# Relative-position bias lines: 16 copies in HBM scratch instead of 128, read back by eight transfers of 16 partitions

## The edit

The scratch in HBM holds 16 copies of each head's line (`SKEW = 16`) instead of 128, so the store writes 0.625 MB instead of 5 MB. The skew over 128 partitions is then read by eight transfers, each of 16 partitions, 16 heads and 512 numbers; each starts 16 elements earlier in the lines than the one before. VectorE waits for all eight.

```diff
+SKEW = 16
...
-        line_dram = nc.dram_tensor("line_scratch", (AH, P, LINE), F32).ap()
+        line_dram = nc.dram_tensor("line_scratch", (AH, SKEW, LINE), F32).ap()
...
-            pool.dma_start(line_dram, line[:, :].rearrange("h (o c) -> h o c", o=1).to_broadcast([AH, P, LINE])).then_inc(l_scr, 16)
+            pool.dma_start(line_dram, line[:, :].rearrange("h (o c) -> h o c", o=1).to_broadcast([AH, SKEW, LINE])).then_inc(l_scr, 16)
...
-                lines = bass.AP(tensor=line_dram.tensor, offset=P - 1, ap=[[LINE - 1, P], [P * LINE, AH], [1, TOK]])
-                pool.dma_start(bias_rows[:, :, :], lines).then_inc(t_landed, 16)
+                for p0 in range(0, P, SKEW):
+                    lines = bass.AP(tensor=line_dram.tensor, offset=P - 1 - p0, ap=[[LINE - 1, SKEW], [SKEW * LINE, AH], [1, TOK]])
+                    pool.dma_start(bias_rows[p0:p0 + SKEW, :, :], lines).then_inc(t_landed, 16)
...
-                dve.wait_ge(t_landed, 16)
+                dve.wait_ge(t_landed, 16 * (P // SKEW))
```

## The computation

```python
def t5_bucket(rel):
    max_exact = REL_BUCKETS // 2
    relf = jnp.maximum(rel, 1).astype(jnp.float32)
    large = max_exact + (jnp.log(relf / max_exact) / math.log(REL_MAX_DIST / max_exact)
                         * (REL_BUCKETS - max_exact)).astype(jnp.int32)
    large = jnp.minimum(large, REL_BUCKETS - 1)
    return jnp.where(rel < max_exact, rel, large)
...
        logits = jnp.einsum('bqhc,bqkc->bqhk', qb, kv_sel).astype(jnp.float32) * (DSA_LATENT ** -0.5)
        bias = rel_bias[t5_bucket(jnp.maximum(qpos[None, :, None] - sel, 0))]
        logits = logits + jnp.moveaxis(bias, 3, 2).astype(jnp.float32)
        logits = jnp.where(valid[:, :, None, :], logits, -jnp.inf)
        p = jax.nn.softmax(logits, axis=-1).astype(kv.dtype)
...
    for layer in range(DEPTH):
        h = rmsnorm(x, ffn_norm_g[layer, 0])
        x = x + 0.5 * swiglu(h, ffn_w_gate[layer, 0], ffn_w_up[layer, 0], ffn_w_down[layer, 0])
        h = rmsnorm(x, mix_norm_g[layer])
        ... (the mixer: layer 0 GLA and SSD, layer 1 the sparse attention)
        h = rmsnorm(x, ffn_norm_g[layer, 1])
        x = x + 0.5 * swiglu(h, ffn_w_gate[layer, 1], ffn_w_up[layer, 1], ffn_w_down[layer, 1])
    return rmsnorm(x, final_norm_g)
```

## The kernel as it stood

| | us |
|---|---|
| median of 3 runs | 2284.5 |
| runs | 2277.31, 2481.31, 2284.5 |
| profiled execution (span) | 2277.6 |
| TensorE matmuls busy | 2186.2 (96%) |
| VectorE busy | 1243.8 (55%) |
| ScalarE busy | 726.5 (32%) |
| GpSimd busy | 49.4 (2%) |

### Profiler output for the unedited kernel

One profiled execution on the slowest core, in us unless ns is written; L12 is line 12 of the kernel. 1 busy time (PEld: TensorE's weight loads), 2 busy tenths in 40 slices (PEclk: granted clock), 3 DMA queues, 4 the chain that ended last, 5 costly groups with the idle time before them and its releaser, 6 DMA issues.

```text
span 2277.6 us, 28155 instructions
## 1 busy us (share of the span) xinstructions
PE 2186.2 (96%) x10212; PEld 1790.3 (79%) x10212; DVE 1243.8 (55%) x2008; ACT 726.5 (32%) x998; POOL 49.4 (2%) x87
## 2 busy tenths in 40 slices
PE   6996999999999989999999999999998999999998
PEld 5885888788878778888888888888765778888886
DVE  6532535588547888535446544435558535535345
ACT  3221223433424543222224222223355653222222
POOL 0000000000000000000000000000001210000000
PEclk8998999999999999999999999999887999999999
DMA  4339333331125316333323333333210003333321
GB/s 141 92 105 135 102 101 83 93 83 47 57 73 131 87 53 187 99 102 92 101 84 102 102 92 93 101 98 87 75 58 1 1 23 99 92 94 100 101 82 67
DMA packets 362749, 200.23 MB, mean 88 GB/s; under 512 B 13507, under 2 KB 356678, under 8 KB 362662
## 3 DMA queue, kind: packets, MB, share of 16 engines
q1 hardware_dynamic: 359238, 184.73, 28.3%
q0 software_dynamic: 3424, 14.35, 3.7%
HBM read 191.55 MB, written 7.37 MB: 87 GB/s over the span
## 4 chain that ended last, share of the span: by engine, by line
PE 85%; DVE 9%; DMA 3%; issue 1%; ACT 1%; SPq 1%; DVEq 0%; ACTq 0%
PE ps L1381 24%; PE ps L1382 24%; PE ps L1383 24%; DMA w_raw<-in_ffn_w_gate 2%; PE ps L1754 2%; PE ps L1776 1%; PE ps L1503 1%; DVE index_scores L1273 1%; DVE w_lo L735 1%; PE ps L1400 1%; PE ps L1402 1%; PE ps L1401 1%; PE ps L1745 1%; DVE stat L1256 1%; DVE index_scores L1258 1%
## 5 line engine op out<-in xcount | busy, mean ns | idle before, releaser
L445 ACT ACTIVATE w_hi<-w_raw 128x1024 fp32r<-128x1024 f32 x351 | 371.7, 1060 | 1120.6 <-PE ps L1383 1051.5
L1381 PE MATMUL ps<-h_hi,w_hi 128*128 128x512 f32 x1704 | 669.4, 393 | 21.5 <-DVE silu_gate L854 18.6
L1382 PE MATMUL ps<-h_lo,w_hi 128*128 128x512 f32 x1704 | 665.8, 391 | 0.0
L1383 PE MATMUL ps<-h_hi,w_lo 128*128 128x512 f32 x1704 | 665.6, 391 | 0.0
L735 DVE TENSOR_TENSOR w_lo<-w_raw,w_hi 128x1024 fp32r<-128x1024 f32 x351 | 428.9, 1222 | 338.1 <-ACT w_hi L445 338.0
L1381 PEld LDWEIGHTS ps<-h_hi,w_hi 128*128 128x128 f32 x1704 | 321.7, 189 | 90.2 <-DVE w_lo L735 21.8
L1383 PEld LDWEIGHTS ps<-h_hi,w_lo 128*128 128x128 f32 x1704 | 321.5, 189 | 67.5
L1382 PEld LDWEIGHTS ps<-h_lo,w_hi 128*128 128x128 f32 x1704 | 321.9, 189 | 66.1
L1381 PE MATMUL ps<-act_hi,w_hi 128*128 128x512 f32 x704 | 273.9, 389 | 0.0
L1382 PE MATMUL ps<-act_lo,w_hi 128*128 128x512 f32 x704 | 273.9, 389 | 0.0
L1383 PE MATMUL ps<-act_hi,w_lo 128*128 128x512 f32 x704 | 273.9, 389 | 0.0
(11 more groups left out here) (273 smaller groups left out, 2068.2 us busy)
## 6 DMA issues: line engine op xcount, KB each, us to landing
w_raw<-in_ffn_w_gate SPq DMA_DIRECT2D x88, 512.0 KB, 3.9
w_raw<-in_ffn_w_up SPq DMA_DIRECT2D x88, 512.0 KB, 3.8
w_raw<-in_ffn_w_down SPq DMA_DIRECT2D x64, 512.0 KB, 3.9
w_raw<-in_hy_w_in SPq DMA_DIRECT2D x44, 512.0 KB, 3.8
w_raw<-in_ffn_w_down SPq DMA_DIRECT2D x32, 384.0 KB, 3.5
w_raw<-in_hy_w_out SPq DMA_DIRECT2D x16, 512.0 KB, 4.1
line_scratch<-line POOLq DMA_DIRECT2D x1, 5120.0 KB, 55.0
acum_rows<-acum_scratch POOLq DMA_DIRECT2D x4, 1024.0 KB, 10.8
```

The source lines that it names most:

```text
L445: act.activation(w_hi[:, s, :], w_raw[:, s, :], ACT.Copy).then_inc(hi_ready, 1)
L1381: pe.matmul(ps[:, bank, :], wh, rh[:, k, :], start=k == 0, stop=False)
L1382: pe.matmul(ps[:, bank, :], wh, rl[:, k, :], start=False, stop=False)
L1383: mm = pe.matmul(ps[:, bank, :], wl, rh[:, k, :], start=False, stop=k == nk - 1)
```

## Measured

New time over old: 0.9957, so close to no change.

| | before | after |
|---|---|---|
| median, us | 2282.3 | 2270.06 (2268.65 to 2271.37) |
| profiled execution (span), us | 2277.6 | 2269.4 |
| time after / before | | 0.9957, 95% interval 0.9945 to 0.997 |

One of the four executions of the kernel before, 2481.31 us, was in a slower state; the ratio leaves it out, and the median of the other three is 2280.09 us. By the ratio the change made the kernel faster by 0.43%, 9.8 us (interval 6.8 to 12.5), by the medians 2280.09 and 2270.06 by 10.0 us. The page's shares are as before (TensorE 96%), and TensorE's matmuls are busy for 2185.2 us against 2186.2. What moved is idle time, in two places: at the store of the lines and at their reading.

A forecast was written before the change was run, and what follows sets the result against it. The prediction took the kernel to be bound by TensorE (96% busy), with DMA costing time only where weights arrive late. 2277.6 - 24 + 9 = 2263 us, some 3 us more for the median: 2266 us, range 2253 to 2281.

The forecast's parts named there:

- the stop at the old store: Store of the lines, issued at 164.86 us: starved weight loads cost TensorE about 24 us, all won by cutting it to 7 us.
- a transfer with 16 adjacent partitions on its SBUF side: Reads from 887 us on: few partitions are slow, as in the store at 95 GB/s, so eight queued reads need about 44 us.
- smaller packets of the reads: At the eight reads: packets of 2 KB instead of 5 KB let weights through about twice as often as the store does.
- 9 us of stop: At the eight reads: about 8 us of stall left, plus 9 us to the time with some clock loss.
- three units and 16 us: Weights in hand during the reads: w_hi and w_lo hold three units, 16 us.
- the eight issues and the landing: Issues on GpSimd, about 1.15 us each, and the landing, needed only by the attention at 1732 us, are off the path.
- The strongest way to slower: Reads starve the weights as hard as the store, 24 us or a little more: gain cancelled, 2290 us; no own chance given.
- 3 us for the median: Added to the sum of 2263 us for the median's place above the fastest run: some 3 us, giving 2266 us.

## Review

### Why the prediction was right about the direction and too hopeful by a third

The main cause: the kernel is bound by TensorE (96% busy), and the change touches it only where weights arrive late. It took away one such stop, of 24 us, at the store of the bias lines, and made another, of 15 us, at their reading. With the store's cut alone (one read of 128 partitions kept, from the smaller scratch) the kernel was 24.4 us below the kernel before, with the eight reads alone 14.8 us above it, and with both 9.8 us below. The first two have 95% intervals of some 5 us to either side, the third 6.8 to 12.5. The counts of matmuls in the traces give the same sizes: 24.7 us less of stop at the store, 15.0 us more at the reads.

The stops, step by step:

1. The forecast put the stop at the old store at 24 us, all of it to be won. Right: 24.4 us measured. The old store moved 5 MB out of 16 partitions in 55.0 us. Now it takes 8.4 us (7 were forecast), and from 200 to 240 us TensorE does 180 matmuls instead of 68.

2. The forecast took a transfer with 16 adjacent partitions on its SBUF side to be slow in either direction, and put the eight reads at 44 us instead of 16.8. Right: about 40 us, at 110 GB/s. Most of the slowness comes from the adjacent partitions, and none from the small source. The same eight transfers, sent to every eighth partition, ran at 181 GB/s and were done in 25 us, and one read of 128 partitions from the same small scratch took 16.2 us. What makes the rest, 25 us against 16, the eight transfers or their partitions, was not separated. The page "SBUF — State Buffer" of the Trainium skill, section "Door 1: The DMA port swizzle", has DMA bandwidth depend on how many of 16 SBUF ports the partitions reach: 4 ports and about 109 GB/s for partitions 0..15. By its formula, an estimate, every eighth partition reaches 8 ports, for which it gives an asymptote of about 218 GB/s. The traces agree: 101 GB/s for the store and 110 for the reads on 16 adjacent partitions, and 181 with every eighth, where the weights took another 26 GB/s (0.21 MB in 8 us).

3. The forecast reckoned that smaller packets of the reads (2 KB against 5 KB) would let weights through twice as often as the store did, and left 9 us of stop. This step failed: it was 15.0 us by the matmul counts, 14.8 us by the run with the reads alone (9.8 to 19.8). The reads' packets are of about 4 KB, not 2: 1.10 MB in 300 packets, 32 of which are shorter than 512 B. The single read before had packets of the same size, 2.46 MB in 601. And the weights did not come through twice as often, but hardly more often at all: 797 packets from 868 to 905 us, 21.5 per us, against 19.9 in the store. For the first 10.6 us after a load was issued into the reads no weight packet moved; why stays open. After that the weights got 300 packets of 512 B in 10 us, against 397 in 20 us in the store, 1.5 times as many per us.

   Two weight loads, issued at 867.95 and 871.77 us, landed only after 40.7 and 38.7 us, when the reads were over; such a load takes 3.8 us otherwise, and one unit is used every 5.44 us. The last copy into `w_hi` before the gap was at 877.33 us, and the four slots of `w_hi` and `w_lo` then carried TensorE to 899.0 us, 21.7 us, where the forecast had three units and 16 us; this term missed in the other direction. TensorE waited 12.1 us in one piece, until 911.07, and the clock was granted at 0.66 from 900 to 920 us, part of that stretch at the lower level of 1.2 GHz: after the 12.1 us of standing still the matmuls started 0.43 us apart until 915.5 us, and 0.23 us apart from then on. There 27 matmuls kept it busy for 8.60 us and not 6.1, another 2.5 us.

   The page "DMA: Bandwidth & Descriptors" of the Trainium skill, section "Queues, rings and completion order", has each DMA engine go round the queues that have work packet by packet. The equal counts (300 against 300 in 10 us) agree; the first 10.6 us without a weight packet show that a load already issued can still wait for its first turn. Its section "SWDGE vs HWDGE vs iDMA" has packets of at most 4096 B preferred, which the reads' packets agree with; the store's were of 5120 B.

4. The forecast held the eight issues and the landing to be off the path. Right: the eight issues took 4.46 us of GpSimd, about 0.56 each and not the 1.15 assumed, and nobody waited for the tile, which VectorE reads from 1723.7 us on.

That the slow reads as such stop TensorE nowhere was shown by issuing the same eight 14 to 18 us apart: TensorE was busy without a gap from 880 to 1040 us, and the kernel was 22.8 us below the kernel before. That run also began the reads 22 us later, so that it is the unbroken queue that costs, and not its early place, is argued and not shown by itself. The strongest way to slower in the forecast, a stop as long as the store's 24 us, did not come. The queue of reads was 15 us shorter (40 us against 55); no run shows whether this alone makes the difference.

The sum was then -24 + 9 = -15 us where it is -24.4 + 14.8 = -9.6. The time of 2270.06 us was within the range of 2253 to 2281, and 4 us from the 2266 forecast, in part by luck: the forecast added 3 us for the median against the profiled execution, and after the change these differ by 0.7 us (2270.06 and 2269.4). Without that term the sum of 2263 us missed the profiled execution by 6 us.

### What to carry to other kernels

Cost a side transfer by how long it keeps the DMA engines from the stream that TensorE lives on. An estimate from these traces: a weight load has 64 packets on each of the 16 engines (512 KB in packets of 512 B), and once the queues alternate it needs 64 times the side transfer's packet time. That is 50 us beside the store, where the slowest load took 49.4. Beside the reads it is 31 us, to which the 10.6 us without a weight packet must be added: some 41 us, measured 40.7. What a load takes must be held against the units in hand (here 21.7 us). A transfer that is split by partitions should spread each part over the whole range (every eighth partition gave 181 GB/s, 16 adjacent ones 110), or the parts should be issued with gaps. Either way the kernel took 2257 us, 13 us less than with the change as it was made. Eight times fewer bytes written brought 24.4 us, and the form of the reads that made this possible gave 14.8 of them back.

### What the runs showed of the hardware

- Beside the stream of weights, a DMA of 16 adjacent partitions ran at 101 GB/s out of SBUF and at 110 GB/s into it; 16 partitions at a distance of eight got 181 GB/s, and 128 partitions 246. The size of the source did not matter: the slowest of the eight reads took 36.2 us from 0.625 MB and 35.7 from 5 MB.
- Once both queues moved packets, they moved equal numbers of them (397 and 397, 300 and 300, 402 and 404), so a stream of 512 B packets beside one of 4 KB got about an eighth of its bytes (0.15 MB against 1.10).
- A weight load that was issued when the other queue was already full got its first packet late: after 10.6 us beside packets of 481 ns, after some 6.5 us beside packets of 279 ns, and after some 3.5 us beside packets of 184 ns. That is 19 to 24 times the packet time of the other queue, an estimate; the cause stays open.
- GpSimd issued each of the eight reads of 16 partitions in 0.56 us and the one read of 128 in 1.15 us. Partitions alone do not set it: the stores, both from 16 partitions, took 1.25 us for 5 MB and 0.78 us for 0.625 MB.
